# Splitting the S5 outputs, loading a stage ahead and scanning in two levels in a hybrid encoder layer

## The diff under test

It has ten parts. **(1)** The S5 tables are stored by ScalarE's queue, each as soon as it is done, and SyncE loads the first x tile after w_ada instead. **(2)** w_in is loaded in three slices; the K and V columns are waited for first, the rest before tile 2. **(3)** The Us stores are issued by quarter after that quarter's cast, each quarter with a semaphore of its own. **(4)** The first pair's K, Q, V and the mask get places above the tiles of stage A and are loaded within it. **(5)** The tables of stage C1 are loaded in stage B, after the K and Q of pair 3 (`c1_tables` holds the 22 loads of before); W comes in 8 pieces of four columns each. **(6)** G2 has 129 slots in the order of the scan, the backward direction stored reversed, and the scan works in it in place: 15 steps over 8 runs of 16 blocks at once, then 7 steps across the runs, then each run is corrected with powers of A. **(7)** The DT products and the mask product of T0 are Pool's. **(8)** All block-local work of the 32 groups, YT, T0 and the block-local y, runs beside the scan and is kept in SBUF (`yall`, `YT`); after the scan TensorE makes only the state part of each group and VectorE adds it to `yall`. U_own is loaded two groups at a time. **(9)** y is stored by two queues, SyncE's and ScalarE's, one DMA a group, even groups first; neither waits for the last store. y_s is now laid out channel, 8 blocks of 64, 64 tiles. **(10)** Stage E: w_glu goes ahead of y, y comes last of the small loads, in four DMAs, and Pool and VectorE wait there for the y stores. w2's place is as it was.

The core of the diff; the new places in SBUF and changed index arithmetic are left out:

```diff
-            sp_c0_store(e)
+            e.dma_start(out=xt[0][:], in_=xext.ap()[0:TA, :].rearrange("(st p) d -> p st d", p=128)).then_inc(s_xt[0], 16)
...
+            act_c0_store(e)
...
+                if ti == NTA + 5:
+                    first_pair_free(e)
+                    kq_load(e, 0)
...
-            e.dma_start(out=win_b[:], in_=w_in.ap().rearrange("(kc p) n -> p kc n", p=128)).then_inc(s_win, 16)
-            n_q, n_kv, n_u = [0, 0], [0, 0], 0
+            for cs_ in (slice(512, 1536), slice(0, 512), slice(1536, 2048)):
+                e.dma_start(out=win_b[:, :, cs_], in_=w_in.ap()[:, cs_].rearrange("(kc p) n -> p kc n", p=128)).then_inc(
+                    s_win[0 if cs_.start == 512 else 1], 16)
...
+                if ti == NTA + 1:
+                    first_pair_free(e)
+                    e.dma_start(out=maskT[:], in_=consts.ap()[:, 640:1152]).then_inc(s_mask, 16)
+                    v_load(e, 0)
...
                     for cc in range(4):
+                        if is_own[ti]:
+                            e.wait_ge(s_ua, 28 + cc + 1)
+                        else:
+                            e.wait_ge(s_uv, 32 * (segof[ti] - 1) + 28 + cc + 1)
                         for gl in range(8):
...
-                                        in_=ud[gl * 16:(gl + 1) * 16, cc, :, :]).then_inc(s_us, 16)
...
+                                        in_=ud[gl * 16:(gl + 1) * 16, cc, :, :]).then_inc(s_us[cc], 16)
...
-            e.wait_ge(s_win, 16)
+            e.wait_ge(s_win[0], 16)
             for ti in range(NTILE):
+                if ti == HALO // TA:
+                    e.wait_ge(s_win[1], 32)
...
             if to == 0:
-                e.wait_ge(s_us, 512 * segof[ti])
+                e.wait_ge(s_us[j], 128 * segof[ti])
...
+        maskT = at_top("maskT", [128, 512])
+        kT = [at_top("kT0", [128, EXT])]
...
+        def kq_load(e, p):
+            e.dma_start(out=kT[p % 2][:], in_=kT_s.ap()[p * 128:(p + 1) * 128, :]).then_inc(s_kq[p % 2], 16)
+            e.dma_start(out=qT[p % 2][:], in_=qT_s.ap()[p * 128:(p + 1) * 128, :]).then_inc(s_kq[p % 2], 16)
...
+                    kq_load(e, p + 2)
+                if p == 1:
+                    c1_tables(e)
...
+                    for q4 in range(4):
+                        for dr in range(2):
+                            qs = slice(16 * dr + 4 * q4, 16 * dr + 4 * q4 + 4)
+                            e.dma_start(out=Wl[:, :, qs, :], in_=W_s.ap()[:, :, qs, :]).then_inc(s_wl[q4 // 2], 16)
...
+            for comp in range(2):
+                e.tensor_copy(out=bass.AP(VD, 480 * comp, [[1152, 128], [32, 15], [1, 32]]),
+                              in_=bass.AP(Wl, (1 + comp) * 4096 + 1, [[12288, 128], [1, 15], [128, 32]])).then_inc(s_pa, 1)
+            e.tensor_copy(out=A512[:, 0, :, :], in_=bass.AP(Wl, 4096 + 16, [[12288, 128], [0, 2], [128, 32]])).then_inc(s_pa, 1)
+            e.tensor_copy(out=A512[:, 1, :, :], in_=bass.AP(Wl, 16, [[12288, 128], [8192, 2], [128, 32]])).then_inc(s_pa, 1)
...
+            for i in range(1, 16):
+                prev = bass.AP(G2, i * 64, [[gp, 128], [1024, 8], [32, 2], [1, 32]])
+                swap = bass.AP(G2, i * 64 + 32, [[gp, 128], [1024, 8], [-32, 2], [1, 32]])
+                cur = bass.AP(G2, (i + 1) * 64, [[gp, 128], [1024, 8], [32, 2], [1, 32]])
...
+                c_dv.up(e.tensor_tensor(out=hP[:], in0=prev, in1=are, op=ALU.mult))
+                c_dv.up(e.tensor_tensor(out=hQ[:], in0=swap, in1=aim, op=ALU.mult))
...
+                c_dv.up(e.tensor_tensor(out=hP[:], in0=hP[:], in1=hQ[:], op=ALU.add))
                 own()
-                last = e.tensor_tensor(out=v4(Hall[:, st + 1, :, :]), in0=v4(hp_[b2][:]), in1=gcat, op=ALU.add)
...
+            for r in range(7):
+                swap = bass.AP(G2, r * 1024 + 32, [[gp, 128], [-32, 2], [1, 32]])
+                own()
+                c_dv.up(e.tensor_tensor(out=hP[:, 0, :, :], in0=G2[:, 16 * r, :, :], in1=A512[:, 0, :, :], op=ALU.mult))
...
+            for r in range(8):
+                for i0, n in ((0, 8), (8, 7)):
+                    first = bass.AP(G2, r * 1024, [[gp, 128], [0, n], [32, 2], [1, 32]])
+                    swap = bass.AP(G2, r * 1024 + 32, [[gp, 128], [0, n], [-32, 2], [1, 32]])
+                    pre = bass.AP(VD, i0 * 32, [[1152, 128], [32, n], [0, 2], [1, 32]])
+                    pim = bass.AP(VD, 480 + i0 * 32, [[1152, 128], [32, n], [0, 2], [1, 32]])
+                    g = G2[:, 16 * r + 1 + i0:16 * r + 1 + i0 + n, :, :]
+                    own()
+                    c_dv.up(e.tensor_tensor(out=hP[:, 0:n, :, :], in0=first, in1=pre, op=ALU.mult))
+                    c_dv.up(e.tensor_tensor(out=hQ[:, 0:n, :, :], in0=swap, in1=pim, op=ALU.mult))
+                    own()
+                    c_dv.up(e.tensor_tensor(out=hP[:, 0:n, :, :], in0=hP[:, 0:n, :, :], in1=g, op=ALU.add))
+                    own()
+                    c_dv.up(e.tensor_tensor(out=g[:, :, 0, :], in0=hP[:, 0:n, 0, :], in1=hQ[:, 0:n, 0, :], op=ALU.subtract))
+                    last = e.tensor_tensor(out=g[:, :, 1, :], in0=hP[:, 0:n, 1, :], in1=hQ[:, 0:n, 1, :], op=ALU.add)
...
+            e.wait_ge(s_tg, 96)
...
+                for comp, dr in ((0, 0), (0, 1), (1, 0)) if j2 == 0 else ((0, 0), (0, 1)):
+                    e.tensor_copy(out=hs_out(comp, j2, dr), in_=hs_in(comp, j2, dr)).then_inc(s_hs[j2], 1)
...
+        H_ORDER = list(range(0, 32, 2)) + list(range(1, 32, 2))
...
+            for gq in range(16):
+                if gq >= 2:
+                    e.wait_ge(s_py, 2 * (gq - 1))
+                e.dma_start(out=U_own[gq % 2][:], in_=Us.ap()[0, gq * 2:(gq + 1) * 2].rearrange(
+                    "g p n -> p g n")).then_inc(s_uown[gq % 2], 16)
+            y_store(e, 0)
+
+        def y_store(e, k):
+
+            for i in range(k, 32, 2):
+                e.wait_ge(s_yfin, i + 1)
+                e.dma_start(out=y_s.ap()[16 * H_ORDER[i]:16 * H_ORDER[i] + 16].rearrange("c s n -> s c n"),
+                            in_=yall[:, H_ORDER[i], :]).then_inc(s_yst[k], 16)
+
+        def y_stored(e):
+            e.wait_ge(s_yst[0], 16 * 16)
+            e.wait_ge(s_yst[1], 16 * 16)
...
+                if g >= 2:
+                    h = g - 2
+                    e.wait_ge(s_t0r, h + 1)
+                    if h >= 2:
+                        e.wait_ge(s_py, h - 1)
+                    e.tensor_tensor(out=T0[h % 2][:], in0=T0r[h % 2][:], in1=maskfb[:], op=ALU.mult).then_inc(s_t0, 1)
...
+        def pe_c3_state(e, i, g):
+            qq, j2 = divmod(g, 2)
+            if i == 0:
+                e.wait_ge(s_ysb, 32)
+                e.wait_ge(s_yt, 64)
+                e.wait_ge(s_tl, 64)
+            if i >= 6:
+                e.wait_ge(s_yfin, i - 5)
+            e.wait_ge(s_hs[j2], 4)
+            yp = h_ps_c[i % 6]
+            for m in range(4):
+                for dr in range(2):
+                    q = dr * 16 + qq
                     mu = m if dr == 0 else 3 - m
...
+                    lhsT = Ys[:, j2, q, :] if mu == 0 else YT[:, g, dr, mu - 1, :]
+                    k = e.matmul(out=yp[:, m * 128:(m + 1) * 128], lhsT=lhsT, rhs=Xs[:, j2, q, :], start=(dr == 0),
+                                 stop=(dr == 1), skip_group_check=True)
+            k.then_inc(s_ph, 1)
...
+                if g < 32:
+                    for dr in range(2):
+                        e.wait_ge(s_yg, 2 * g + dr + 1)
+                        e.activation(out=YT[:, g, dr, :, :].rearrange("p k x -> p (k x)"), in_=yg_ps[dr][:, 0:384],
+                                     func=AF.Copy).then_inc(s_yt, 1)
...
+                    h = g - 1
+                    e.wait_ge(s_tg, 3 * h + 1)
+                    if h >= 2:
+                        e.wait_ge(s_t0, h - 1)
+                    e.activation(out=T0r[h % 2][:], in_=t0_ps[:, 0:2, :], func=AF.Copy).then_inc(s_t0r, 1)
...
+                    e.activation(out=yall[:, g - 2, :].rearrange("p (n m) -> p n m", m=4),
...
+            e.activation(out=hs_out(1, 0, 1), in_=hs_in(1, 0, 1), func=AF.Copy).then_inc(s_hs[0], 1)
+            for dr in range(2):
+                e.activation(out=hs_out(1, 1, dr), in_=hs_in(1, 1, dr), func=AF.Copy).then_inc(s_hs[1], 1)
+            y_store(e, 1)
...
+            for i, g in enumerate(H_ORDER):
+                e.wait_ge(s_ph, i + 1)
+                e.wait_ge(s_ysb, g + 1)
+                e.tensor_tensor(out=yall[:, g, :].rearrange("p (n m) -> p n m", m=4),
+                                in0=h_ps_c[i % 6][:].rearrange("p (m n) -> p n m", m=4),
+                                in1=yall[:, g, :].rearrange("p (n m) -> p n m", m=4), op=ALU.add).then_inc(s_yfin, 1)
...
-            e.dma_start(out=yt[:], in_=y_s.ap()[:, t, :].rearrange("(c p) n -> p c n", p=128)).then_inc(s_sm, 16)
...
+            if t == 0:
+                e.dma_start(out=wglu_b[:], in_=w_glu.ap().rearrange("(kc p) n -> p kc n", p=128)).then_inc(s_wglu, 16)
```

(4 more changed lines are left out.)

289 lines of the change are left out of this document (143 added, 146 removed).

## What the kernel has to compute

```python
mod = silu(c) @ w_ada + b_ada                 # sh1, sc1, g1, sh2, sc2, g2
h = rmsnorm(x, norm1_g) * (1 + sc1) + sh1
q, k, v, u = split(h @ w_in)                  # 512 columns each; q, k rotary
attn = dilated_attention(q, k, v)             # (128,1), (512,4), (2048,16) windows, 8 heads x 64
ssm = s5_bidirectional(u)                     # below
g = gelu(ssm + d_skip * u); ssm = g * sigmoid(g @ w_glu + b_glu)
x = x + g1 * (concat(rmsnorm(attn), rmsnorm(ssm)) @ w_o)
h = rmsnorm(x, norm2_g) * (1 + sc2) + sh2
x = x + g2 * ((silu(h @ w1) * (h @ w3)) @ w2) # hidden 2816
y = rmsnorm(x, final_g)
```

## Baseline

| | us |
|---|---|
| median of 3 runs | 3163.27 (3161.97 to 3164.04) |
| the profiled execution: its time, its span | 3184.67, 3183.0 (cores 3155.3 to 3183.0) |
| stages 0, A, B, C1, C2/C3, E | 0-226, -988, -1353, -1492, -1845, -3183 |
| TensorE, VectorE, ScalarE, Pool busy | 2368.0, 1649.5, 1046.6, 425.9 |

### Profiler output for the unedited kernel

One profiled execution on the slowest core, in us unless ns is written; L12 is line 12 of the kernel. 1 busy time (PEld: TensorE's weight loads), 2 busy tenths in 40 slices (PEclk: granted clock), 3 DMA queues, 4 the chain that ended last, 5 costly groups with the idle time before them and its releaser, 6 DMA issues.

```text
span 3183.0 us, 42736 instructions; the slowest of 8 cores (3155.3 to 3183.0 us)
## 1 busy us (share of the span) xinstructions
PE 2368.0 (74%) x13404; PEld 1287.6 (40%) x13404; DVE 1649.5 (52%) x3461; ACT 1046.6 (33%) x1503; POOL 425.9 (13%) x542
## 2 busy tenths in 40 slices
PE   6943899976781979836006606999999999999996
PEld 6941344433440545412004403444444444444443
DVE  4942666655660656628772224645555455546432
ACT  2004455545651766624012211322222131313110
POOL 1800121402204220035003210000000000000000
PEclk9999899988995887968558857999999999999998
DMA  5567567886627993185003386526363535344140
GB/s 136 152 216 189 112 153 147 173 180 210 222 98 214 115 175 101 35 243 175 0 1 47 51 160 149 143 84 175 101 151 105 140 114 132 129 117 140 60 145 34
DMA packets 245080, 415.53 MB, mean 131 GB/s; under 512 B 115840, under 2 KB 138784, under 8 KB 240768
## 3 DMA queue, kind: packets, MB, share of 16 engines
q1 hardware_dynamic: 149984, 271.06, 29.6%
q0 software_dynamic: 84480, 140.69, 22.5%
q10 hardware_dynamic: 10400, 1.05, 0.3%
HBM read 354.31 MB, written 94.27 MB: 141 GB/s over the span
## 4 chain that ended last, share of the span: by engine, by line
PE 49%; DVE 14%; DMA 12%; issue 10%; SPq 7%; POOL 3%; ACT 3%; ACTq 1%; DVEq 1%; POOLq 0%
PE ps_h L1640 16%; PE ps_mm L1664 10%; PE pj_ps L655 9%; SPq L1291 5%; DMA xt<-xext 3%; DMA w<-w3b 2%; PE ps_acc L969 2%; DMA xt<-xoth 2%; PE ps_mm L1615 2%; PE ps_mm L1617 2%; PE pj_ps L652 2%; PE ps_s L952 2%; POOL Us L603 2%; PE tp_ps L625 1%; PE ps_ss L1602 1%
## 5 line engine op out<-in xcount | busy, mean ns | idle before, releaser
L1640 PE MATMUL ps_h<-h2T,w 128*128 128x512 bf16 x2816 | 647.2, 388 | 25.5 <-DMA w<-w3b 13.9
L655 PE MATMUL pj_ps<-hT,win_b 128*128 128x512 bf16 x1664 | 400.6, 387 | 46.5 <-DVE hT L759 27.1
L1640 PEld LDWEIGHTS ps_h<-h2T,w 128*128 128x128 bf16 x2816 | 279.7, 101 | 368.4 <-issue 67.1
L1664 PE MATMUL ps_mm<-actT,w_b 128*128 128x512 bf16 x1408 | 305.2, 379 | 0.0
L1734 ACT ACTIVATE silu<-ps_h 128x512 f32<-128x512 f32 x176 | 103.5, 592 | 443.8 <-PE ps_h L1640 443.8
L655 PEld LDWEIGHTS pj_ps<-hT,win_b 128*128 128x128 bf16 x1664 | 158.1, 99 | 218.5 <-issue 64.6
L1907 DVE TENSOR_TENSOR actT<-ps_h,silu 128x512 bf16<-128x512 f32 x176 | 121.0, 689 | 230.2 <-PE ps_h L1640 214.8
L683 ACT ACTIVATE sqj<-xt 128x1024 bf16<-128x1024 f32 x144 | 151.1, 1049 | 252.0 <-DMA xt<-xext 225.9
L985 ACT ACTIVATE pT<-ps_s 128x1024 bf16<-128x1024 f32 x192 | 194.6, 1023 | 113.2 <-PE ps_s L952 108.5
L969 PE MATMUL ps_acc<-pTm,vd 128*65 128x128 bf16 (+1 forms) x1280 | 169.6, 295 | 56.0 <-DMA vd<-v_s 33.9
L625 PE MATMUL tp_ps<-ident_b,xn 128*128 128x128 bf16 x1152 | 101.7, 225 | 143.0 <-DVE xn L753 57.6
(11 more groups left out here) (210 smaller groups left out, 3321.0 us busy)
## 6 DMA issues: line engine op xcount, KB each, us to landing
xt<-xoth SPq DMA_DIRECT2D x24, 2048.0 KB, 8.3
w<-w1b SPq DMA_DIRECT2D x176, 256.0 KB, 2.9
w<-w3b SPq DMA_DIRECT2D x176, 256.0 KB, 3.3
wada<-w_ada SPq DMA_DIRECT2D x16, 1536.0 KB, 8.0
xt<-xext SPq DMA_DIRECT2D x12, 2048.0 KB, 19.1
Us<-ud POOLq DMA_DIRECT2D x128, 128.0 KB, 8.1
Uc<-Us SPq DMA_DIRECT2D x64, 256.0 KB, 4.1
xT<-xTown POOLq DMA_DIRECT2D x8, 2048.0 KB, 13.0
```

The costliest lines, as they stand in the source:

```text
L655: i = e.matmul(out=pj_ps[n % 4][:], lhsT=win_b[:, kc, col0:col0 + 128], rhs=hT[b][:, kc, :], start=(kc == 0), stop=(kc == 7))
L1640: i = e.matmul(out=h_ps[n % 4][:], lhsT=w13[k % 3][:, wi, kc, :], rhs=h2T[:, kc, :], start=(kc == 0), stop=(kc == 7))
L1664: i = e.matmul(out=bank[:], lhsT=w2_b[:, j, dc * 128:(dc + 1) * 128], rhs=actT[:, j, :], start=(j == 0), stop=(j == NFC - 1))
```

## Measured

Faster: a run takes 6.7% less time than it did.

The changed kernel takes 2952.92 us (median of 4 runs), where the kernel before took 3162.62 in the same measurement. The ratio is 0.9326, interval 0.9303 to 0.935: 213 us less, or 210 by the two medians. Forecast were 2922, with 2860 to 2985 around it; the time lies 3 us above the forecast's own range of 2890 to 2950.

A forecast was written before the change was run, and what follows sets the result against it. Each stage was read as opening with engines waiting for loads, the S5 stretch as two serial halves, scan then store-held output loop. Terms summed to 241 us: 2944 against the profiled execution, median 2922, own range 2890 to 2950, all cases 2860 to 2985.

The forecast's parts named there:

- Stage 0, -15: Stage 0: S5 table stores moved to ScalarE's queue, only Yb left late; 15 us less (10 to 18).
- Stage A, start, -18: Start of stage A: ScalarE's first drain 45 us after the barrier instead of 63; 18 us less (10 to 24).
- Stage A, Us stores, -42: Stage A: Us stores cut by quarter shorten the waits at segment boundaries and the stage's end; 42 us less.
- loads ahead, +6: Stage A: loading the first pair's K, Q, V and the mask (6.3 MB) there costs 6 us (0 to 15).
- Stage B, -22: Stage B: 6.3 MB gone shortens the chain to V of pair 2; 22 us less, not 37 (5 to 37).
- rival (c): Stage B: Pool's issue, not bytes, sets V of pair 2; +17 to +22, 2944 us; chance 0.13.
- C1, -20: Stage C1: table loads moved into stage B, last stop for Uc 43 us after the barrier, not 63; 20 less (12 to 26).
- S5, -140: S5 scan and outputs: 352 us becomes 212, scan 174 with Pool's conflict plus 38 after it; 140 us less.
- Rival (a): S5 scan: no conflict of Pool and VectorE, scan 118, 56 less; 2866 us; chance 0.12.
- rival (b): S5 scan: heavier conflict, Pool waits for VectorE too, scan reaches 200; +32, stage A +9; 2963 us; chance 0.18.
- Last stage, +3 and +7: Last stage: later start on y costs 3 us (-8 to +12), y's 256-byte pieces stalling w1 and w3 7 (0 to 20).
- Rival (d): Last stage: y's 256-byte pieces hold back w1 and w3, slower from 31 us a tile; 3232 us at 40; chance 0.02.

The follow-up runs named there:

- e1: The kernel before, without edit, profiled a second time; 3174.96 us.
- e9: Changed kernel, S5 tables again stored after w_ada, first x loaded in stage A, y read in 2 KB pieces; stage 0 215.1 us, last stage 1335.5.
- e8: Changed kernel with Us stores again issued only after a segment's last cast, the next cast waiting for all; stage A 766.0 us.
- e7: Changed kernel with the first pair's K, Q, V and the mask loaded at the start of stage B again; one execution, 2991.5 us.
- e12: The changed kernel again, without edit, on another chip; 2971.4 us, 0.9344 of the kernel before.
- e5: Changed kernel with the 32 stores of y on three queues (SyncE, ScalarE, Pool) instead of two; 2975.8 us.
- e6: Changed kernel with V of pairs 2 and 3 issued ahead of the copies of w1 and w3; runs of 2944.8 and 2969.8 us, stage B 310.5.
- e2: Changed kernel with Pool's DT and mask products cut to 8 columns from group 2 on; scan stretch 120.0 us, S5 stage 162.2.
- e4: Changed kernel with the factors A of the 15 long steps read from PSUM; scan stretch 149.5 us, S5 stage 192.2.
- e10: e6 plus one PSUM operand for VectorE in carries and long steps, local work giving up one bank of y; 2899.6 and 2894.9 us.
- e11: e10 with y kept, stored and reread as bf16, first w1b and w3b loads held until y has landed; 2890.0 us, 0.9079 of the kernel before.

## Review

### Why the prediction was right, and where it was off

The direction, the order of size and where the gain lies (140 of 241 in the S5 stage) were right; the time lies in the range. By profiled executions the difference is 3184.67 - 2942.87 = 241.8, against 241 forecast. In the measurement it is 210 to 213. The first agreement is partly luck: the step "the median is 21 below that execution, 3163.3 - 241" took a difference between executions, perhaps between chips, for a fixed distance (e1). The changed kernel's profiled execution stands 10 below its own median. On the second pair of traces the stages sum to -218, so some 23 to 30 us of the forecast gain are not there, and the table tells where.

**Stage 0, -15: 16 to 19.** Right in size, and its working holds: W goes early and only Yb is stored late, at 199.3. But the gain stands under the queue's name, and the queue is not most of it. Queue and x load together are worth 7 (e9); the other 11 go with W's stores standing ahead of Yb's.

**Stage A, start, -18: 19.** The forecast put ScalarE's first drain 45 us after the barrier instead of 63. It comes at 253.0, 43.9 after it.

```profile
L731 ACT ACTIVATE qraw<-pj_ps x80: 577/597/598, 253.0 to 598.2; 128x512 bf16<-128x512 f32 x80
```

**Stage A, Us stores, -42: -25, and loads ahead, +6: +17.** These two terms are the largest part of the miss. The first let each of the next tile's casts follow its quarter's landing with no wait, and valued the boundary at 15 us, twice, and 12 more; in fact the eight waits left sum to 25.7, and undoing the quarters costs 25.5 (e8). The second took the mean share of 0.58 as room for 6.3 MB; its own sentence said that "just before it the share is full", and its bound of 15 was nearer than its value (e7, 17). 19 and 25 less 17 are the 27 of the second pair; the first pair has 39, and where its other 12 come from stays open.

**Stage B, -22: 19 to 29.** V of pair 2 came 180.2 us after the barrier, where the forecast's bytes gave 205.6 - 22 = 183.6. So bytes set that chain and rival (c), Pool's issue, is out. The stall grew to 21.8, not 30, as pairs 0 and 1 did not gain the whole 37 us: TensorE reached it 158 us after the barrier where it was 190. It varies: 17 to 22 over the cores of this trace, 20 to 26 in e12, 25 to 32 in e5. That the copies should stand behind V was the reading's best lead, and the forecast used it only to cap a gain: it is worth 32 us in stage B (e6).

**C1, -20: 11 to 14.** TensorE's last stop for Uc came 48.3 us after the barrier, not 43, and the 75 us behind it stood. The miss is in the transfer ahead of that stop: the forecast had 11 MB in about 40 us, and the DMA engines, full at a share of 1.00, moved 13 MB at 270 GB/s in these 48. The pieces of W hold SyncE for 12.3 us, but before, with W in one issue of 0.6 us, the issues behind it took as long (7.5 for four of Uc, 21.3 for Yb's). So bytes explain the miss, and the split of W need not be its cause. Which bytes are the 2 MB more, and what W in one piece would give, no run shows.

**S5, -140: -153.** Scan undisturbed 118: 120.0 (e2). Loss by Pool 56: 40. The term that was mis-sized is this loss. The forecast let one VectorE operation pass per Pool operation; so it goes for the short ones, but beside long ones the two alternate and Pool is slowed as well: its busy time is 90 us where the forecast had 70. Rival (a), no conflict, would have ended the scan at 118, and is out. Of rival (b) the mechanism came, Pool waiting for VectorE too (1.28 for 0.83), but not its price: the scan ended at 159.7 and not at 200. The local work beside it was done 95 us after the barrier, not 127, and cost nothing. By the Trainium skill's SBUF — State Buffer (SBUF: two separate sides) the pair of ports is locked for a whole instruction where the VectorE operation has two SBUF inputs, and whichever came first has it; the trace agrees, at 1.15 us with two SBUF tiles and 0.69 with one of them in PSUM (e4), and in e10 36 of the 40 us of loss are gone. The "full 70" that the prediction drew from the rule did not come.

The tail, 38 from the scan's end to the barrier: 42.5, made up otherwise. The adds take 19 us and not 30, since TensorE's granted clock was half (0.50) only until 1565, then 0.97 and from 1570 on 1.00; with that, VectorE's own 0.6 us an add sets the pace. But the barrier comes 14 us after the last add. The step that failed is "the stores no longer count ... 8 MB at 283 GB/s ... run beside the adds, and the last lands about 4 us into the next stage": they ran at 200 GB/s, from the barrier on beside the next stage's loads, and the last landed 33 us into it.

**Last stage, +3 and +7: +9 to +10.** The size is right and the reason is not. 256-byte pieces of y were to cost w1 and w3 a microsecond a tile; they cost nothing that shows (e9). From the 27% that the Trainium skill's DMA: Bandwidth & Descriptors (Why small descriptors are slow) gives for a 256-byte piece the prediction estimated +3; the traces show no such cost here. The waits for w3b are 5.5 us where they were 13.9, but the kernel before has 1.7 in its second trace (e1), so they say nothing either way:

```profile
PE ps_h L1781 <- DMA w<-w3b: 5.5, 7, 1.8
...
POOL yt L1670 <- DMA y_s<-yall: 30.2, 1, 30.2
```

What lengthened the stage is the second line: Pool holds the load of y until the stores have landed, and VectorE starts 43.1 us after the barrier instead of 32.4. Over all cores that start is 11 to 13 us later in both pairs of traces, and the rest of the stage 2 us shorter. Rival (d), the slower kernel, needed 31 us a tile and had none.

### What to carry to other kernels

Moving work beside a serial chain is worth its own length less what the two engines take from each other. Between VectorE and Pool that price is read off one group of rows with and without the neighbour, and one operand of VectorE in PSUM takes it away: 36 us of 160 here. A store that leaves the critical path still has to land before its reader starts: divide its bytes by a rate that the trace shows for stores in that stretch, not by the best rate of a load, and add what else moves in that time. And a load put ahead of a barrier is paid for in the stage that it moves to: here 17 of 21 us.

### What the runs showed of the hardware

- A VectorE operation with one operand in PSUM is not held up by Pool: 0.69 us for 512 elements beside Pool's products, 1.09 to 1.15 with both in SBUF (e4). Carries of 16 elements, 0.66 beside Pool, ran at 0.18 with an operand in PSUM, less even than the 0.27 with Pool quiet (e2, e10).
- Issues of the y stores on SyncE's and ScalarE's queues lasted between 0.6 and 7.8 us, and a third queue shortened nothing (e5). Halving the bytes, with the number of pieces as it was, moved the landing of the last store from 47 to 7 us behind the last add (e11).
- Behind one stop of 22 us TensorE was granted 0.50 for 20 us, then 0.72 and 0.87, and from 60 us behind it mostly 0.91 to 1.00, as without the stop (e6).
- The same kernel took 3162.6, 3180, 3182 and 3194.5 us in four measurements, the last three on three chips: 32 us apart. In the changed kernel it is stage A that moves, from 723.5 to 740.
